# The heads' reciprocal root on ScalarE, as a logarithm and an exponential, in place of GpSimd's power

### What is the reference?

```python
def _head_rmsnorm(y, w, n_heads):
    b, s, width = y.shape
    yf = y.astype(jnp.float32).reshape(b, s, n_heads, width // n_heads)
    yf = yf * lax.rsqrt(jnp.mean(yf * yf, axis=-1, keepdims=True) + EPS)
    return (yf.reshape(b, s, width) * w.astype(jnp.float32)).astype(y.dtype)
...
        y_sb = _head_rmsnorm(_merge_heads(y_sb), sb_norm_w[i], SB_HEADS) * jax.nn.silu(sb_z)
...
        y_ml = jax.nn.sigmoid(ml_o) * _merge_heads(y_ml)
        y_ml = _head_rmsnorm(y_ml, ml_norm_w[i], ML_HEADS) * jax.nn.silu(ml_z)
        y = jnp.concatenate([y_sb, y_ml], axis=-1) @ w_out[i]
        h = h + _rmsnorm(y, post_norm_w[i])
```

### What does the change do?

ScalarE makes `rstd` as exp(-0.5 ln(ss + eps)) in two instructions, between its second piece of mLSTM weights and the sigmoids of the step, and GpSimd's addition and power are gone. The semaphores keep their counts.

```diff
+            def head_rstd(b):
+
+                until(act, ss_done, 2 * b + 2)
+                until(act, ml_gated, b)
+                nc.scalar.activation(rstd[:], ss[:], ACT.Ln, bias=eps[:, 0:1]).then_inc(mean_done, 1)
+                until(act, mean_done, b + 1)
+                nc.scalar.activation(rstd[:], rstd[:], ACT.Exp, scale=-0.5).then_inc(rstd_done, 1)
+
             def evacuate(d, s, n):
...
                     evacuate(c - LAG, sd, 0)
                 if has(c, 0):
                     weigh(c, 1)
+                if has(c, NORM_LAG):
+                    head_rstd(c - NORM_LAG)
+                if has(c, 0):
                     squash(c, s)
                     carry(c, 0)
...
         @block.gpsimd
         def _(pool):
             def head_norms(b, s):
-                until(pool, ss_done, 2 * b + 2)
-                until(pool, ml_gated, b)
-                nc.gpsimd.tensor_tensor(ss[:], ss[:], eps[:], ALU.add).then_inc(mean_done, 1)
-                until(pool, mean_done, b + 1)
-                nc.gpsimd.tensor_tensor(rstd[:], ss[:], minus_half[:], ALU.pow).then_inc(rstd_done, 1)
                 until(pool, scaled_done, b + 1)
                 until(pool, silu_done, b + 1)
                 nc.gpsimd.tensor_tensor(y[s][:, 0:SB_WIDTH], y[s][:, 0:SB_WIDTH], gates[s][:, 0:GROUP], ALU.mult)\
                     .then_inc(sb_y_done, 1)
```

### Where does the old version spend its time?

The page is one execution under the profiler, slowest core; times in us unless marked ns, Lnnn a source line. Parts: engine busy times, 40 slices in busy tenths (PEclk is TensorE's granted clock), DMA queues, the critical chain, the costliest instruction groups (busy, mean ns, idle before and its releaser), DMA issues. The chain is left out here.

```text
span 1905.8 us, 28441 instructions
## 1 busy us (share of the span) xinstructions
PE 1809.1 (95%) x9068; PEld 1472.2 (77%) x9068; DVE 1130.1 (59%) x1761; ACT 980.6 (51%) x2029; POOL 730.6 (38%) x969
## 2 busy tenths in 40 slices
PE   5999999999779999999999999996899999699998
PEld 4888888878358888888888888885688887588887
DVE  5431214555348788878897988784665565343333
ACT  4421213321247777878777778775566665311111
POOL 2100000000027767777777777775345545100000
PEclk9999999999879999999999999997699999899999
DMA  5657776121195647364746475522445543422221
GB/s 171 161 172 215 223 188 180 50 88 44 58 263 164 188 124 230 125 194 127 234 129 193 129 238 171 163 92 83 149 155 166 165 154 105 174 78 75 74 74 45
DMA packets 193020, 276.98 MB, mean 145 GB/s; under 512 B 66453, under 2 KB 128085, under 8 KB 183813
## 3 DMA queue, kind: packets, MB, share of 16 engines
q1 hardware_dynamic: 189656, 262.93, 45.3%
q0 software_dynamic: 3248, 12.62, 1.9%
HBM read 187.33 MB, written 88.18 MB: 145 GB/s over the span
## 5 line engine op out<-in xcount | busy, mean ns | idle before, releaser
L906 PE MATMUL b_late<-w_split,spare 128*128 128x512 f32 x1536 | 439.5, 414 | 10.8 <-POOL b_ident L722 5.7
L738 POOL TENSOR_TENSOR b_a_lo<-b_aT,b_a_hi 128x512 fp32r<-128x512 f32 (+1 forms) x320 | 367.1, 1147 | 25.6
L1011 DVE TENSOR_TENSOR_SCAN b_buf<-b_y,b_buf 128x511 f32<-128x511 f32 (+2 forms) x320 | 358.1, 1119 | 9.7
L906 PEld LDWEIGHTS b_late<-w_split,spare 128*128 128x128 f32 x1536 | 267.1, 191 | 53.3 <-POOL b_ident L722 5.9
L736 POOL CAST b_a_hi<-b_aT 128x512 fp32r<-128x512 f32 (+1 forms) x320 | 181.9, 568 | 204.2 <-PE b_o L882 162.8
L1021 DVE SCALAR_TENSOR_TENSOR b_buf<-b_buf,b_y 128x512 f32<-128x512 f32 (+2 forms) x320 | 189.3, 592 | 112.4 <-PE b_y L868 110.0
L519 PE MATMUL a_po<-uT_hi,w_split 128*128 128x512 f32 x768 | 241.6, 396 | 2.1 <-DVE w_split L392 2.1
L940 ACT ACTIVATE b_aT<-b_turned 128x512 f32<-128x512 f32 (+1 forms) x320 | 170.7, 533 | 76.6 <-POOL b_a_lo L738 73.5
L949 ACT ACTIVATE b_buf<-b_y 128x512 f32<-128x512 f32 (+2 forms) x320 | 171.4, 536 | 75.0 <-PE b_y L862 73.3
L951 ACT ACTIVATE b_buf<-b_buf 128x512 f32<-128x512 f32 (+2 forms) x320 | 181.9, 568 | 10.2
L844 PE MATMUL b_turned<-b_ident,b_buf 128*128 128x128 f32 x1088 | 172.8, 274 | 1.4 <-ACT b_aT L940 1.3
(11 more groups left out here) (224 smaller groups left out, 3485.7 us busy)
## 6 DMA issues: line engine op xcount, KB each, us to landing
spare<-u_pair SPq DMA_DIRECT2D x64, 1024.0 KB, 5.4
proj_n<-b_p_out SPq DMA_DIRECT2D x64, 256.0 KB, 5.7
c_gates<-proj_n SPq DMA_DIRECT2D x16, 768.0 KB, 4.4
w_raw<-in_w_in POOLq DMA_DIRECT2D x5, 2048.0 KB, 10.3
x_in<-in_x SPq DMA_DIRECT2D x16, 512.0 KB, 4.3
qk_hi<-stage_hi SPq DMA_DIRECT2D x32, 256.0 KB, 2.6
qk_lo<-stage_lo SPq DMA_DIRECT2D x32, 256.0 KB, 3.2
u_pair<-uT_hi SPq DMA_DIRECT2D x16, 512.0 KB, 4.1
```

Source lines behind the costliest of these rows:

```text
L738: nc.gpsimd.tensor_tensor(lo[:, cols], raw, hi[:, cols].bitcast(F32), ALU.subtract).then_inc(lo_done, 1)
L906: mm = pe.matmul(late[:], u_in[f % US][:, u_part, k, :], w[:, k, :], start=(i == 0), stop=(i == PASSES - 1))
L1011: nc.vector.tensor_tensor_scan(down, y[u % YS][:, 1:keys][:, ::-1], down, b[:, keys - 1:keys], ALU.add, ALU.subtract).then_inc(log_done, 1)
```

### How long did it take before?

| what | value |
|---|---|
| median of three runs | 1906.68 us (1905.47 to 1907.0) |
| the profiled execution: its own time, its span | 1907.6 us, 1905.8 us |
| PE busy in the span | 1809.1 us (95%) |
| DVE, ACT, POOL busy in the span | 1130.1 us (59%), 980.6 us (51%), 730.6 us (38%) |
| one steady step of the mLSTM and output stage | 17.86 us |
| table loads of ScalarE at L1553 (exponential), at L1581 (sigmoid) | 15 and 16, 1283 ns each |

### What did the forecast say?

TensorE was taken to set the steady pace, so time could move only at the stage's ends: about 3 us at the start plus 2.6 at the end, 1901 us, or about 1904 with one further load; predicted 1902.5, range 1898.5 to 1907.0.

### Faster or slower?

The kernel needs nearly the same time, 0.48% more.

With the change the kernel takes 1913.05 us (median of 14 runs, 1911.44 to 1923.51), before 1905.18 us (14 runs, 1900.53 to 1911.6). The ratio is 1.0048, 95% interval 1.0033 to 1.0062: slower by about half a per cent, where a gain of 0.2% had been forecast. The profiled execution took 1913.32 us, its span is 1911.5 us.

A forecast was written before the change was run, and what follows sets the result against it.

The forecast's parts named there:

- the two operations are cheap: Two added ScalarE operations on 12 columns, priced by a tiny one at 0.25 us each, about 0.5 us.
- the end gains: Stage end: root ready near 1610.5, 2.7 us earlier, most of TensorE's 3.23 us wait; gain about 2.6 us.
- how many loads: Open term, each tile: if the exponential's automatic load lacks the logarithm, one further load of 1.28 us eats the start's gain.
- The sum: Whole kernel: 1906.7 - 5.6 = 1901 us without a further load per tile, about 1904 with it; 1902.5 taken.
- The case of two loads: Logarithm and exponential each load a table per tile, 2.56 us more on ScalarE; near 1911 us; any slower outcome 0.06.
- Its steady term: Slower case, steady part: late ScalarE delays a turn in each of twelve steady tiles by 0.3 us.
- the steady part hides everything: Steady mLSTM and output stage: added ScalarE work stays hidden, as ScalarE keeps about 6 us idle per 17.9 us tile.
- the slow gatings at the start: First two tiles: VectorE's four gatings, 4.23 us beside GpSimd's products, may overlap less of them.
- The start's gain: First two tiles: root 1.2 us earlier, 1.2 to 2 us gained for each, about 3 us.

### Why was the prediction wrong?

**The main cause.** The kernel is slower, 1913.05 us against 1905.18, because the logarithm and the exponential each bring a table load of 1.28 us on ScalarE in every tile, two beyond the two loads that were there. With the set that holds both functions loaded by hand ahead of the tile's first exponential, and the two operations left in their place, the kernel took 1897.57 us, 0.38% less than the kernel before on the same chip (1905.96). Of the 9.7 us that the stage grew with the change, from one profiled execution of each, 8.0 arose in the 13 steps between the stage's start and end, which had been taken to hide everything.

**Right: the two operations are cheap, and alone they stay hidden in the steady part.** They take 0.30 and 0.21 us, 0.51 in all, where 0.5 had been priced from a tiny operation of another stage. Without further loads the steady step is 17.86 us, as before.

**Right: the end gains.** The forecast was 2.6 us from a root that no longer queues behind GpSimd's products, with one load. With one load, named by hand, the last part of the stage fell from 32.7 to 30.0 us; with the change's two it fell to 31.4.

**The step that failed: how many loads.** The sum was taken between no further load in a tile (1901 us) and one (about 1904), on the thought that only the exponential's set might lack the logarithm. The automatic loads brought neither function the other's: the trace after has a load ahead of the logarithm and another ahead of the exponential, 16 of each. With no further load, and with one, both by naming the set by hand, the kernel took 1897.57 and 1902.22 us: both ends of that sum were near, and the case of the change lay outside them. Ahead of this stage, the attention alternates the same two functions with no load between, but that stage loads its set by hand once and has no sigmoid to drive it out; nothing in the trace before showed which set an automatic load brings. The Trainium skill, on the page ScalarE: Activation LUTs, section Table sets: the hidden batching unit, counts one load for a logarithm followed by an exponential, since one set has both. The runs agree only where that set was named by hand: then one load ahead of the logarithm served both; the automatic choice made two.

**The case of two loads was priced, and given too little chance.** It was named as the strongest way to slower, with two loads per tile, 2.56 us together, and a time near 1911 us (its parts add up to 1911.8), at 6 in 100 for any slower outcome. Its parts, against the profiled executions, were these. The two first tiles were to lose 2.8 us together; the two stretches of the start in which TensorE waits behind the root grew by 2.0 us (28.7 to 30.7, from the stage's first scores to the third tile's) and by 1.6 us (9.9 to 11.5, from the third tile's first product with the state to the fourth tile's scores), and the whole start by 3.2 (56.2 to 59.4), as a little more of it ran at TensorE's higher clock. The end was to keep 1.3, which it did (32.7 to 31.4). Twelve steady tiles were to lose 0.3 us each, 3.6 in all; the 13 steps between start and end lost 8.0 (230.6 to 238.6), about 0.61 each. So that case had the loads and the end right and the start nearly. Its steady term was less than half of what it is, and for another reason: a late turn of a tile was named, while TensorE waited for the carried product; for the turn the trace shows no steady wait. In all, the case's loss of 5.1 us is short of the 7.9 measured.

**The second step that failed: the steady part hides everything.** That ScalarE is idle for about 6 us of each 17.9 us tile was read as room for 6 us more. The idle time is in several pieces, and what counts is one hand-over: ScalarE empties a buffer (the carried product) that TensorE's next product needs, and before the change that was done 2.9 us ahead. The root with its two loads takes 3.15 us ahead of it. With one further load (1.86 us in all) the step stayed at 17.86 us; with two it was 18.47; with a third, put in between the two operations, 19.77 (1934.8 us for the kernel), a full load more. In the steady part a load below the edge is free, and above it the third was paid in full in every tile. Letting ScalarE make the carried product ahead of the root didn't help (1914.8 us): TensorE then waited for VectorE's numerator, which stands behind the root by another way.

**Wrong, but small: the slow gatings at the start.** VectorE's four gatings in the first tiles, 4.23 us before, were thought to overlap less with GpSimd's products once the root came earlier. They took 4.30 us with the change and also with no further load: the sigmoids, and with them GpSimd's product, moved along with the root. The start's gain with no further load was still larger than forecast, 6.5 us (56.2 to 49.7) and not 3. In the two stretches in which TensorE waits behind the root it gained 1.1 us (28.7 to 27.6) and 1.0 us (9.9 to 8.9), where 1.2 to 2 had been forecast for each tile. The other 4.4 us lie in the two stretches behind these (6.6 to 4.8, and 11.0 to 8.4), where the same matmuls ran at a higher clock: the granted clock from 1340 to 1360 us was 0.83 in that execution and 0.60 before, a mean over stretches at 1.2 and at 2.4 GHz (four score matmuls took 1.06 us at the one level and 0.60 at the other); in that execution it fell again after TensorE had waited 3.01 us for a carried product and then 1.42 us for the numerator. What of these 4.4 us belongs to the change is not shown: they are one execution of each kernel.

### What carries over to other kernels?

Before a function moves to ScalarE, write down the sequence of functions in one round of the loop and the table set that each load brings; where two functions share a set, name the set by hand ahead of the first of them, since here the automatic loads took a set for each. Size the room of an engine at its next hand-over to the engine that sets the pace (when was the product ready, when was it wanted) and not by its idle share; here 2.9 us counted, not 6. If a case is priced and nothing in the trace speaks against it, it deserves a chance to match.

### What did the runs show of the hardware?

A table load costs its 1.28 us and nothing that can be seen beside: with the change it begins 0.02 us after the operation ahead of it ends (1335.41 to 1335.43), the logarithm begins 1.29 us after its load begins (1335.43 to 1336.72), and a third further load per tile lengthened the step by 1.30 us. The Trainium skill, on the page ScalarE: Activation LUTs, section What ACT_TABLE_LOAD costs, gives about 1283 ns for the load and about 1380 ns more for a drain at each switch of sets. The first agrees with the trace; the second doesn't show in it.

VectorE's four gatings take 4.23 to 4.30 us where GpSimd multiplies 128x512 and then 128x1024 elements beside them, and 2.16 to 2.18 us in the steady part before, where only the 128x512 product falls into them; four operations of the same kind and shape (L1743 before) with no GpSimd operation beside them took 1.14 us. That GpSimd is what slows them was not tested by a run of its own.
